# A hybrid encoder layer on eight cores: the strictly lower mask moves from the 128x128 matrices to their diagonal blocks of 16

**Trace summary.** One profiled execution on the slowest core, in us unless ns is written; L12 is line 12 of the kernel. 1 busy time (PEld: TensorE's weight loads), 2 busy tenths in 40 slices (PEclk: granted clock), 3 DMA queues, 4 the chain that ended last, 5 costly groups with the idle time before them and its releaser, 6 DMA issues. The chain is left out here.

```text
span 1044.3 us, 15343 instructions; the slowest of 8 cores (1031.4 to 1044.3 us)
## 1 busy us (share of the span) xinstructions
PE 902.6 (86%) x5434; PEld 774.1 (74%) x5434; DVE 652.1 (62%) x1251; ACT 480.8 (46%) x1037; POOL 271.5 (26%) x572
## 2 busy tenths in 40 slices
PE   5997959999999999879945557899879899999986
PEld 4786748778888888868832435788868899998875
DVE  3783668667876896787635673444437855555473
ACT  4474535545555555664135352232334544444431
POOL 4800544255545644575301330000000000000001
PEclk9998969999999999999965867899999899999998
DMA  7336112532233222312007303000009565566601
GB/s 191 120 127 179 53 55 74 150 109 57 75 108 93 75 75 67 85 61 77 6 18 191 109 1 142 1 1 1 1 9 324 181 185 181 190 216 186 196 18 41
DMA packets 53947, 105.11 MB, mean 101 GB/s; under 512 B 22508, under 2 KB 23788, under 8 KB 53488
## 3 DMA queue, kind: packets, MB, share of 16 engines
q1 hardware_dynamic: 53872, 104.13, 32.7%
HBM read 94.28 MB, written 9.83 MB: 100 GB/s over the span
## 5 line engine op out<-in xcount | busy, mean ns | idle before, releaser
L562 PE MATMUL pre_h<-pre_x_hi,pre_w_lo 128*128 128x512 f32 (+1 forms) x440 | 185.7, 422 | 18.8 <-DVE pre_w_lo L1011 10.1
L564 PE MATMUL pre_h<-pre_x_hi,pre_w_hi 128*128 128x512 f32 (+1 forms) x440 | 166.0, 377 | 0.0
L563 PE MATMUL pre_h<-pre_x_lo,pre_w_hi 128*128 128x512 f32 (+1 forms) x440 | 165.2, 375 | 0.0
L2286 DVE TENSOR_TENSOR tail_w_lo<-early_w_raw,tail_w_hi 128x1024 fp32r<-128x1024 f32 x84 | 101.6, 1223 | 60.7 <-ACT tail_w_hi L2205 60.6
L2205 ACT ACTIVATE tail_w_hi<-early_w_raw 128x1024 fp32r<-128x1024 f32 x84 | 87.6, 1055 | 57.7 <-PE tail_low_ps L2147 29.6
L562 PEld LDWEIGHTS pre_h<-pre_x_hi,pre_w_lo 128*128 128x128 f32 x440 | 85.3, 194 | 36.4 <-DVE pre_w_lo L1011 10.5
L1011 DVE TENSOR_TENSOR pre_w_lo<-pre_w_raw,pre_w_hi 128x1024 fp32r<-128x1024 f32 x55 | 72.6, 1322 | 61.5 <-ACT pre_w_hi L787 61.4
L2145 PE MATMUL tail_low_ps<-tail_xT_hi,tail_w_lo 128*128 128x256 f32 x352 | 100.6, 286 | 0.7 <-DVE tail_xT_lo L2339 0.7
L2146 PE MATMUL tail_low_ps<-tail_xT_lo,tail_w_hi 128*128 128x256 f32 x352 | 100.4, 285 | 0.0
L2147 PE MATMUL tail_low_ps<-tail_xT_hi,tail_w_hi 128*128 128x256 f32 x352 | 100.4, 285 | 0.0
L563 PEld LDWEIGHTS pre_h<-pre_x_lo,pre_w_hi 128*128 128x128 f32 x440 | 85.4, 194 | 14.6 <-issue 3.8
(11 more groups left out here) (344 smaller groups left out, 2077.3 us busy)
## 6 DMA issues: line engine op xcount, KB each, us to landing
early_w_raw<-w_tail SPq DMA_DIRECT2D x84, 512.0 KB, 4.7
pre_w_raw<-w_in SPq DMA_DIRECT2D x55, 512.0 KB, 4.3
pre_x_raw<-xT SPq DMA_DIRECT2D x32, 256.0 KB, 6.5
scratch_blocks_L<-pre_L SPq DMA_DIRECT2D x12, 256.0 KB, 2.1
scratch_hT<-pre_lat_out SPq DMA_DIRECT2D x8, 256.0 KB, 6.4
lat_kv<-scratch_hT SPq DMA_DIRECT2D x4, 512.0 KB, 7.5
tail_affine<-affine SPq DMA_DIRECT2D x2, 1024.0 KB, 10.2
lat_w_raw<-w_uq SPq DMA_DIRECT2D x3, 512.0 KB, 6.9
```

The lines of the kernel that those rows point to most:

```text
L562: pe.matmul(acc, w_lo[:, slot, ws], x_hi[:, k, cols], start=(k == 0), stop=False)
L563: pe.matmul(acc, w_hi[:, slot, ws], x_lo[:, k, cols], start=False, stop=False)
L564: op = pe.matmul(acc, w_hi[:, slot, ws], x_hi[:, k, cols], start=False, stop=(k == KD - 1))
L2286: dve.tensor_tensor(w_lo[:, u % RING], w_raw[:, u % RAW], w_hi[:, u % RING].bitcast(F32), ALU.subtract).then_inc(w_lo_done, 1)
```

**Starting point.**

| | us |
|---|---|
| median of 3 runs (range) | 1044.43 (1043.69 to 1054.84) |
| the profiled execution | 1046.02 |
| its span, slowest core (others from 1031.4) | 1044.3 |
| TensorE matmuls busy | 902.6 (86%) |
| VectorE busy | 652.1 (62%) |
| ScalarE busy | 480.8 (46%) |
| GpSimd busy | 271.5 (26%) |

**Task.**

```python
g = jnp.cumsum(chunks(g), axis=-1)
decay = jnp.exp(jnp.where(tri_incl, g[..., :, None] - g[..., None, :], -jnp.inf))
lower = jnp.where(tri_strict, jnp.einsum('nbhid,nbhjd->nbhij', k_beta, k) * decay, 0.0)
...
sol = lax.linalg.triangular_solve(lower + jnp.eye(CHUNK), rhs,
                                  left_side=True, lower=True, unit_diagonal=True)
attn = jnp.where(tri_incl, jnp.einsum('nbhid,nbhjd->nbhij', q, k) * decay, 0.0)
```

**Patch.** L is made from the decay without a mask, so that its upper half holds finite values that are not used. The substitution multiplies the transposed blocks by a strictly triangular 16x16 mask (`strict`) before it subtracts them from the identity; its later steps read only entries below the diagonal of the blocks. GpSimd's masks go; VectorE masks `dif` for the attention of tiles 14 and 15 alone.

```diff
@@ substitute
             low = blk[:, b].rearrange("p i j -> p j i")
-            eng.tensor_tensor(inv[:, b], ident_b[:], low, ALU.subtract).then_inc(inv_step, 1)
+            eng.tensor_tensor(part[:], low, strict[:], ALU.mult).then_inc(inv_step, 1)
+            eng.wait_ge(inv_step, n + 1)
+            eng.tensor_tensor(inv[:, b], ident_b[:], part[:], ALU.subtract).then_inc(inv_step, 1)
...
-        def masks(eng, m):
+        def mask(eng, m):
 
             eng.wait_ge(dec_done, m + 1)
-            reached(eng, L_done, m)
-            eng.tensor_tensor(dec[:, 0], dif[:, m % 2], each(below[:]), ALU.mult).then_inc(masked, 1)
-            if own(m):
-                reached(eng, attn_done, own_of(m))
-                eng.tensor_tensor(dec[:, 1], dif[:, m % 2], each(upto[:]), ALU.mult).then_inc(masked_q, 1)
+            reached(eng, attn_done, own_of(m))
+            eng.tensor_tensor(dec[:], dif[:, m % 2], each(upto[:]), ALU.mult).then_inc(masked_q, 1)
@@ GpSimd, the setup
+            pool.memset(strict[:], 1.0).then_inc(const_sem, 1)
...
-            put(below[:], ones[:], ALU.is_gt, 0.0, 0, [[-1, P]], 1)
...
+            put(strict[:], strict[:], ALU.is_gt, 0.0, 0, [[-1, BASE], [1, BASE]], 0)
@@ GpSimd, each round
                     substitute(pool, e)
                 if m is not None:
-                    if m <= LATE:
-                        masks(pool, m)
                     decayed(m)
@@ ScalarE, p_decays
-                reached(act, masked, m - 1)
+                reached(act, L_done, m - 1)
@@ VectorE, p_lower
-                dve.wait_ge(masked, m + 1)
+                dve.wait_ge(dec_done, m + 1)
...
-                    op = dve.scalar_tensor_tensor(lower(m)[:, h], (b2 if own(m) else b3)[:, h], made[:, m % VB_RING, 2, h:h + 1], dec[:, 0, h],
+                    op = dve.scalar_tensor_tensor(lower(m)[:, h], (b2 if own(m) else b3)[:, h], made[:, m % VB_RING, 2, h:h + 1], dif[:, m % 2, h],
                                                   ALU.mult, ALU.mult)
@@ VectorE, each round
-                if late:
-                    masks(dve, m)
+                if late and own(m):
+                    mask(dve, m)
```

More of the change, by code:

```diff
@@ L196, in prefix @@
         scal = s.sb("scal", [P, TILES, 5 * HEADS])
-        ident, ones, upto, below, diag = (s.sb(n, [P, P]) for n in ("ident", "ones", "upto", "below", "diag"))
+        ident, ones, upto, diag = (s.sb(n, [P, P]) for n in ("ident", "ones", "upto", "diag"))
         corner = s.sb("corner", [P, NL, P])
@@ L211, in prefix @@
         dif = s.sb("dif", [P, 2, HEADS, P])
-        dec = s.sb("dec", [P, 2, HEADS, P])
+        dec = s.sb("dec", [P, HEADS, P])
         L = s.sb("L", [P, 2, HEADS, P])
         blk, inv = s.sb("blk", [HEADS * NB, 2, BASE, BASE]), s.sb("inv", [HEADS * NB, 2, BASE, BASE])
-        part = s.sb("part", [HEADS * NB, BASE * BASE // 4])
+        part = s.sb("part", [HEADS * NB, BASE, BASE])
+        strict = s.sb("strict", [HEADS * NB, BASE, BASE])
         u_blk = s.sb("u_blk", [P, 2, HEADS, BASE])
@@ L255, in prefix @@
         vb_done, kdec_done, qd_done = (s.sem(n) for n in ("vb_done", "kdec_done", "qd_done"))
-        masked, masked_q = s.sem("masked"), s.sem("masked_q")
+        masked_q = s.sem("masked_q")
         gram_k_done, gram_q_done = s.sem("gram_k_done"), s.sem("gram_q_done")
@@ L271, in prefix @@
         solve_ps = [solve0, solve1]
-        N_MASKS = 1 + 2 + 2 * NL + 2 + 1
-        N_CONSTS = 8
-        INV = 1 + 2 * (BASE - 2)
+        N_MASKS = 1 + 1 + 2 * NL + 2 + 2
+        N_CONSTS = 9
+        INV = 2 + 2 * (BASE - 2)
         LAST_STEP = TILES + 3
@@ L348, in substitute @@
                 row = inv[:, b, 0:k, k:k + 1].broadcast_to(shape)
-                to = part[:, 0:shape[1] * shape[2]].rearrange("p (j i) -> p j i", j=k)
+                to = part[:].rearrange("p j i -> p (j i)")[:, 0:shape[1] * shape[2]].rearrange("p (j i) -> p j i", j=k)
                 rest = inv[:, b, 0:k, k + 1:]
-                eng.wait_ge(inv_step, n + 2 * k - 1)
+                eng.wait_ge(inv_step, n + 2 * k)
                 eng.tensor_tensor(to, by, row, ALU.mult).then_inc(inv_step, 1)
-                eng.wait_ge(inv_step, n + 2 * k)
+                eng.wait_ge(inv_step, n + 2 * k + 1)
                 eng.tensor_tensor(rest, rest, to, ALU.subtract).then_inc(inv_step, 1)
-        def masks(eng, m):
+        def mask(eng, m):
             eng.wait_ge(dec_done, m + 1)
-            reached(eng, L_done, m)
-            eng.tensor_tensor(dec[:, 0], dif[:, m % 2], each(below[:]), ALU.mult).then_inc(masked, 1)
-            if own(m):
-                reached(eng, attn_done, own_of(m))
-                eng.tensor_tensor(dec[:, 1], dif[:, m % 2], each(upto[:]), ALU.mult).then_inc(masked_q, 1)
+            reached(eng, attn_done, own_of(m))
+            eng.tensor_tensor(dec[:], dif[:, m % 2], each(upto[:]), ALU.mult).then_inc(masked_q, 1)
         @block.sync
@@ L1119, in p_attention @@
                 dve.wait_ge(masked_q, own_of(m + 1))
-                dve.tensor_tensor(attnT[m - OWN_T0], b3[:], dec[:, 1], ALU.mult).then_inc(attn_done, 1)
+                dve.tensor_tensor(attnT[m - OWN_T0], b3[:], dec[:], ALU.mult).then_inc(attn_done, 1)
             def spread(e):
```

**Effect.** Slower: a run takes 0.63% more time than it did.

The changed kernel took 1049.38 us, the kernel before 1043.38 us (medians of 20 runs each). The ratio, after to before, is 1.0063 with a 95% interval of 1.0049 to 1.0077, about 6.6 us. All ratios leave out runs in which the cores of one die were slowed at a lower clock, so they differ a little from those of the medians.

A forecast was written before the change was run, and what follows sets the result against it. TensorE-filled projection rounds were taken as the bound, the inverse's chain deciding little until the last four tiles. Full rounds at -1 to +2 us and perhaps 0.9 us for the last tile were netted to ±2 us: 1044 us, range 1039 to 1050.

The forecast's parts named there:

- the rounds that TensorE fills: Projection rounds carrying the recurrence's tiles before the last four: lost waits and later spreads together about -1 to +2 us.
- the last tile: End of the recurrence, where nothing is masked behind it: the added operation costs perhaps 0.9 us.
- the waits gone: VectorE's waits for the GpSimd mask in the full rounds: 1.1 to 4.1 us falls away.
- four spreads of 0.95 us: VectorE's spreads in the full rounds: up to four come later, each handing 0.95 us to TensorE.
- The size of the operation: Sixteen added GpSimd operations on 32x256 elements in the substitution: 0.95 us each, from 0.85 us plus a 0.1 us gap.
- The step that failed: Full rounds: only up to four later spreads pass 0.95 us to TensorE, about -1 to +2 us with waits removed.
- 135.8 us of GpSimd's idle time: GpSimd's idle time ahead of its thirteen substitutions, 95 to 440 us; cited for the chain deciding little there.
- two waits of the spread: VectorE's waits for the substituted blocks from 95 to 440 us: only twice, 4.9 us in all.
- The masks' price: Masks removed: 1.1 to 4.1 us of waiting in full rounds, about 0.7 us for each of the last three tiles.
- The last tiles: Last four tiles: substitutions start 0.7 to 1.1 us earlier, last 0.95 us longer; the spread waiting at 459.04 us hardly moves.
- The strongest other way: All sixteen substitutions pass their 0.95 us to TensorE: 15 us cost, the kernel at 1059.6 us.

**Why the prediction was wrong.**

The main cause of the measured 6.6 us is the added GpSimd operation of the substitution: with it alone, the masks kept, the kernel took 1.0120 of the time before, 12.5 us. With the masks gone and nothing added it took 0.9948, 5.4 us less. The two sum to 7.1 us, which is the change within the intervals.

The prediction was no change, 1044 us. The measured median of 1049.38 us lies inside the range of 1039 to 1050, but the ratio of 1.0063 lies clear of 1, on the slower side. The sum was loose besides: its terms, -1 to +2 us for the rounds that TensorE fills and 0.9 us for the last tile, give 0 to 3 us and not -2 to +2, and the waits gone (1.1 to 4.1 us) and four spreads of 0.95 us span -4.1 to +2.7 us in those rounds.

- **The size of the operation** was right: 0.95 us estimated, 0.85 us at the median, and 1.0 us more for a substitution.
- **The step that failed** is the one that let only "up to four later spreads" of the full rounds hand their 0.95 us on, -1 to +2 us. It followed the inverse to the spread alone (the product with which VectorE puts the inverse's blocks on the diagonal), and took 135.8 us of GpSimd's idle time and two waits of the spread as slack. That idle time was itself a wait for blocks that SyncE stores and loads, and with the operation added alone the spread waited no longer for the inverse in those rounds (2.2 us, 2.9 before, means of eight cores). The substitution's end has a second user: SyncE waits for it to store the inverse, 157.7 us between 95 and 440 us, and issues the loads of w and x behind that, in program order. Held by 1.5 us each tile, without a hold on the inverse itself, SyncE cost 8.4 us (4 to 13): 1.0102 of the time before, against 1.0021 with the same GpSimd operation for which nobody waits. Late loads stop ScalarE, VectorE and TensorE in turn: with the operation added alone, TensorE's waits for VectorE's right-hand side grew from 2.3 to 6.0 us. They also go out beside the store of the next tile's L, for which SyncE waits 40.3 us in the changed kernel and 29.3 before (means of eight cores), and the next substitution starts late.
- **The masks' price** was put at the waits they ended, 1.1 to 4.1 us, and some 0.7 us for each of the last three tiles, together 3.2 to 6.2 us. Removed alone they were worth 5.4 us, so the size was right, the reason only in part: VectorE's convolution steps became shorter as well, 767 ns instead of 798 in the mean of eight cores.
- **A GpSimd operation for which nobody waits** was priced at nothing. One of 1.8 us a tile cost 7.6 us, with VectorE busy 10.3 us longer over the same instructions. VectorE's convolution steps over 128x512 elements took 0.75 to 0.76 us where they overlapped no GpSimd instruction and up to 2.41 us where they did. A VectorE subtraction of two operands in SBUF that started inside that operation took 2.37 us instead of 1.23 and ended 1.07 us behind its end, while VectorE's copies out of PSUM inside another one took 0.28 us, as they do elsewhere. The Trainium skill says in "SBUF — State Buffer", section "SBUF: two separate sides", that a VectorE instruction with two inputs in SBUF and a GpSimd instruction that reads SBUF need the same pair of ports, and that the one that starts first keeps it to its end while the other is blocked. The traces agree with that. That this blocking is the whole 7.6 us is not shown.
- **The last tiles** came out as forecast in sum: no change from tile 11 to tile 15 (78.1 us between their spreads before, 78.0 after, means of eight cores). The forecast had the masks' gain and the operation's cost cancel there; alone they came to -3.2 and +1.3 us, in one execution each, so that they cancel this well is partly luck. Within these tiles the last one pays 1.3 us (14.9 us between the last two spreads, 13.6 before) where 0.9 was forecast.
- **The strongest other way** that the prediction named, every substitution passing on its 0.95 us, 15 us in all, was close to the operation's own cost of 12.5 us, but by luck: it was named for TensorE's wait at the spread, and the masks' gain was not set against it.

How the 12.5 us split is open. An estimate from the holds, in proportion to their lengths: the mere operation 1.0/1.8 of 7.6 us, about 4 us; the held loads 1.0/1.5 of 8.4 us, about 6 us; the rest, 2 to 3 us, would be the later inverse. That part is not shown: with the masks gone and a GpSimd operation of 1.0 us holding the spread alone, the kernel took 1.0031 of the time before with an interval of 0.9989 to 1.0072, some 4 us over what the operation itself would cost, and not clear of nothing. Issuing w earlier and giving x six buffers, to free the loads, did not settle it: the kernel before took 1.0142 of its time and the changed one 1.0190, since SyncE then stood 106.5 us for slots of w, and L was late.

**What to carry to other kernels.**

When an operation gets longer, list all that wait for its end, the queue that issues the transfers first: what stands behind that wait in program order can be on the path as well, as the loads were here, however idle the engine itself is. Price an operation on GpSimd with what it does to VectorE: taking a whole-tile mask away from each of the 16 tiles (13 on GpSimd, 3 on VectorE) was worth 5.4 us here, and one more GpSimd operation a tile for which nobody waited cost 7.6 us. Moving the mask to where the data is smaller paid here only when it fitted into an operation that was there already: with one select in place of the two first operations the kernel was 5.4 us faster than before instead of 6.6 us slower.

**What the runs showed of the hardware that was not expected.**

- 16 GpSimd operations of 1.8 us each, whose result no instruction waited for, made the kernel 0.73% longer and VectorE's busy time 10.3 us longer.
- A select on GpSimd over 32x256 elements took 0.63 us at the median, a product of the same size 0.85 us.
- A VectorE instruction with two operands in SBUF, started inside a GpSimd operation of 1.8 us that reads SBUF, took 2.37 us instead of 1.23; convolution steps that overlapped no GpSimd instruction never took more than 0.76 us.
- A hold of 1.5 us in SyncE's program became 4.0 us in the round behind the loads of x.
- In the changed kernel a wait of 3.92 us for TensorE was followed by matmuls of 0.63 us instead of 0.40; for 3.2 us the granted clock was 0.50, the 1.2 GHz level, where it had been at the 2.4 GHz level.
